# A hybrid decoder trunk on one core: row halves in the expert gather, and state-space sample products in half units

**Profiler page.** How to read it: one execution, slowest core, us unless ns; L and a number is a source line. 1 busy time by engine, 2 the same in 40 slices (tenths; PEclk the granted TensorE clock), 3 DMA queues, 4 the chain that set the end, 5 groups by cost and what they waited for, 6 DMA issues and landing times.

```text
span 1380.9 us, 19548 instructions
## 1 busy us (share of the span) xinstructions
PE 1270.5 (92%) x7946; PEld 742.3 (54%) x7946; DVE 570.7 (41%) x1304; ACT 284.3 (21%) x532; POOL 52.9 (4%) x43
## 2 busy tenths in 40 slices
PE   5988999988989999999799989999999799999995
PEld 2565777765544444444366656555566444444442
DVE  1534663554351322232554456676401612332224
ACT  2333223220121000000233242234100310000001
POOL 0000000000000000000000041132000000000000
PEclk9999999998999999999999999999999899999998
DMA  9503213478559999997623135413802499999970
GB/s 391 233 0 127 76 62 123 179 308 356 219 224 419 419 418 417 397 386 308 269 106 122 61 132 191 170 63 149 317 5 106 177 419 419 418 419 411 391 285 39
DMA packets 53134, 336.01 MB, mean 243 GB/s; under 512 B 5184, under 2 KB 5696, under 8 KB 15536
## 3 DMA queue, kind: packets, MB, share of 16 engines
q1 hardware_dynamic: 51664, 323.32, 58.4%
q0 software_dynamic: 1376, 11.36, 2.1%
HBM read 318.70 MB, written 15.96 MB: 242 GB/s over the span
## 4 chain that ended last, share of the span: by engine, by line
PE 82%; DVE 6%; DMA 3%; issue 3%; ACT 2%; POOL 2%; SPq 1%; DVEq 0%; ACTq 0%
PE bank L1290 24%; PE bank L698 24%; PE bank L1264 6%; PE bank L1215 5%; PE bank L1325 5%; PE bank L715 2%; PE bank L775 2%; DMA pool<-w_ada_in 2%; PE bank L1163 2%; DMA pool<-moe_w_up_in 1%; POOL pool L643 1%; PE bank L1147 1%; PE bank L746 1%; DVE x L2432 1%; POOL pool L641 1%
## 5 line engine op out<-in xcount | busy, mean ns | idle before, releaser
L698 PE MATMUL bank<-h,pool 128*128 128x320 f32 x1280 | 370.2, 448 | 10.6 <-ACT pool L1545 3.3
L1290 PE MATMUL bank<-pool 128*32 128x512 f32 (+1 forms) x2304 | 340.8, 594 | 12.2 <-PE bank L1290 6.7
L698 PEld LDWEIGHTS bank<-h,pool 128*128 128x128 f32 x1280 | 247.3, 196 | 127.4 <-issue 28.5
L1290 PEld LDWEIGHTS bank<-pool 128*32 128x32 f32 (+1 forms) x2304 | 106.7, 118 | 226.3 <-issue 213.1
L1264 PE MATMUL bank<-pool 128*128 128x128 f32 (+1 forms) x768 | 93.1, 279 | 2.5 <-issue 2.5
L1264 PEld LDWEIGHTS bank<-pool 128*128 128x128 f32 (+1 forms) x768 | 89.7, 193 | 4.7 <-issue 2.7
L1325 PE MATMUL bank<-pool 128*128 128x320 f32 x256 | 76.1, 441 | 9.2 <-PE bank L1290 6.7
L2432 DVE SCALAR_TENSOR_TENSOR x<-bank,mod,x 128x256 f32<-128x256 f32 x64 | 30.7, 480 | 107.6 <-PE bank L1325 107.6
L2432 DVE SCALAR_TENSOR_TENSOR x<-bank,pool,x 128x256 f32<-128x256 f32 x64 | 30.7, 480 | 107.2 <-PE bank L1325 107.0
L1325 PEld LDWEIGHTS bank<-pool 128*128 128x128 f32 x256 | 46.2, 189 | 50.7 <-issue 30.9
L1215 PE MATMUL bank<-pool 128*128 128x320 f32 x256 | 69.3, 433 | 0.3 <-PE bank L1215 0.3
(11 more groups left out here) (405 smaller groups left out, 1214.5 us busy)
## 6 DMA issues: line engine op xcount, KB each, us to landing
pool<-moe_w_gate_in SPq DMA_DIRECT2D x64, 1024.0 KB, 13.3
pool<-moe_w_up_in SPq DMA_DIRECT2D x64, 1024.0 KB, 15.7
pool<-moe_w_down_in SPq DMA_DIRECT2D x64, 1024.0 KB, 10.8
pool<-w_ada_in SPq DMA_DIRECT2D x48, 1024.0 KB, 8.5
pool<-ssd_w_in_in SPq DMA_DIRECT2D x20, 1024.0 KB, 7.0
pool<-ab_w_in_in SPq DMA_DIRECT2D x16, 1024.0 KB, 22.2
pool<-ssd_state_in SPq DMA_DIRECT2D x4, 2048.0 KB, 11.4
ssd_s_out<-pool SPq DMA_DIRECT2D x4, 2048.0 KB, 8.8
```

The source lines that it names most:

```text
L698: mm = pe.matmul(b[:, 0:T], ws[kk // 4][:, kk % 4, mt * P:(mt + 1) * P], rhs[:, kk * T:(kk + 1) * T], start=(kk == 0), stop=(kk == nk - 1))
L1290: mm = pe.matmul(b[at:at + w_, :], lhs(kk0 + kk)[:, at:at + w_], ws[e][:, o_:o_ + BANK], start=(first and kk == 0), stop=(last and kk == p ...
```

**Old kernel.**

- time, median of 3 runs: 1383.8 us (1382.0 to 1386.72)
- profiled execution, time and span: 1382.8 us, 1380.9 us
- PE (matmul) busy: 1270.5 us, 92%
- PE weight loads busy: 742.3 us, 54%
- VectorE (DVE) busy: 570.7 us, 41%
- ScalarE (ACT) busy: 284.3 us, 21%
- chain that ended last: PE 82%, DVE 6%, DMA 3%, issue 3%
- gather products (L1264) on the chain: 6%
- transfers: 336.01 MB, mean 243 GB/s, 419 GB/s in several slices of both expert stages

**Computes.**

```python
def _ssd_scan(x, dt, a, bm, cm, s0):          # per chunk
        y = jnp.einsum('btsgr,bsgrp->btgrp', cb[..., None] * seg * dtc[:, None], xc)
        y = y + jnp.einsum('btgn,bgrpn->btgrp', cc, s) * jnp.exp(cum)[..., None]
        x_end = xc * (jnp.exp(cum[:, -1:] - cum) * dtc)[..., None]
        s = jnp.exp(cum[:, -1])[..., None, None] * s + jnp.einsum('bsgn,bsgrp->bgrpn', bc, x_end)

def _moe(h, p, layer):
    scores = jax.nn.sigmoid((t @ p['router_w']).astype(jnp.float32))
    ...
    act = jax.nn.silu(jnp.einsum('td,edf->tef', t, p['moe_w_gate'][layer])) * jnp.einsum('td,edf->tef', t, p['moe_w_up'][layer])
    y = jnp.einsum('tef,efd->td', act * combine[..., None], p['moe_w_down'][layer])
```

**Change tried.** In the gather, the 64 sample rows are kept twice over the 128 partitions: the first four 128-column blocks of the sample tokens lie in partitions 0 to 63, the last four in partitions 64 to 127. The products of the two halves alternate, each into its own bank, on the two row halves of the array; before, all of them used partitions 0 to 63, one bank after the other. So that the one-hot matrix also stands in both halves, the router's scores of the sample tokens are computed twice (the second copy by a product over the last 64 tokens), the running count of chosen tokens uses a constant that counts within each half, and the ScalarE and VectorE instructions work on 128 partitions in place of 64.

In the state-space mixer the 8 sample products of a group are cut in two runs of four: one in the middle of the group's fourth unit (after its fourth product), one at its end. The outputs of the group move from the end of its fourth unit to the middle of the next unit. After the last unit, a conditioning product stands on each side of the last group's outputs.

```diff
@@ projections
+                            if kk == 3:
+                                for stage in amid.get(4 * _g + mt, []):
+                                    stage()
@@ ssd
                     pe.matmul(bank_for_dve()[:, :], CO1[:, (SX + SG + gi) * T + P:(SX + SG + gi) * T + PROMPT], S0, start=True, stop=True).then_inc(dve_full, 1)
+
+                def sample_states(gi, a_):
                     pe.wait_ge(masked_ready, gi + 1)
-                    for i in range(SEQS):
-                        a_, tile = divmod(i, 4)
+                    for tile in range(STRIPS):
                         rows_ = slice(tile * STRIP, (tile + 1) * STRIP)
                         pe.matmul(bank_for_dve()[:, :], BM[rows_, a_ * P:(a_ + 1) * P], XEND[rows_, 2 * BANK:3 * BANK],
                                   start=True, stop=True).then_inc(dve_full, 1)
...
                     at_unit(u + 2, states, gi)
-                    at_unit(u + 3, outputs_of, gi)
-                projections(h, DK, 10, bank_for_act, act_full, {}, after)
-                conditioning(COND_LAST)
+                    amid_unit(u + 3, sample_states, gi, 0)
+                    at_unit(u + 3, sample_states, gi, 1)
+                    if gi + 1 < SG:
+                        amid_unit(u + 4, outputs_of, gi)
+                projections(h, DK, 10, bank_for_act, act_full, {}, after, amid)
+                cond_product()
+                outputs_of(SG - 1)
+                cond_product()
+                cond_turn()
+                cond_turn()
                 norm_of_group(SG - 1)
@@ experts, TensorE
-                for c, (at, k_) in enumerate(tiles):
+                for c, at, k_ in ((0, 0, P), (1, P, P), (2, T - P, P), (2, PROMPT, C)):
                     mm = pe.matmul(b[0:k_, c * E:(c + 1) * E], HT[:, at:at + k_], MK("strip_sum"), start=True, stop=True)
...
-                pe.matmul(upto, MK("upto"), CHOSEN, start=True, stop=False)
+                pe.matmul(upto[:, 0:(TILES - 1) * E], MK("upto"), CHOSEN[:, 0:(TILES - 1) * E], start=True, stop=False)
+                pe.matmul(upto[:, (TILES - 1) * E:], MK("upto_twice"), CHOSEN[:, (TILES - 1) * E:], start=False, stop=False)
@@ gather
                     banks = [bank_for_act(), bank_for_act()]
-                    for first, last in ((0, TILES - 1), (TILES - 1, TILES)):
-                        for i, b in enumerate(banks):
-                            for q in range(4):
-                                kk = 4 * i + q
-                                for c in range(first, last):
-                                    k_ = tiles[c][1]
-                                    mm = pe.matmul(b[:, q * P:(q + 1) * P], HTOK[0:k_, c * D + kk * P:c * D + (kk + 1) * P], OH[0:k_, c * P:(c + 1) * P],
-                                                   start=(c == 0 and q == 0), stop=(c == TILES - 1 and q == 3))
-                            if last == TILES:
-                                mm.then_inc(act_full, 1)
+                    def rows_of(c, kk, r, b, q):
+                        return pe.matmul(b[:, q * P:(q + 1) * P], HTOK[r, c * D + kk * P:c * D + (kk + 1) * P], OH[r, c * P:(c + 1) * P],
+                                         start=(c == 0 and q == 0), stop=(c == TILES - 1 and q == 3))
+
+                    for i, b in enumerate(banks):
+                        for q in range(4):
+                            for c in range(TILES - 1):
+                                rows_of(c, 4 * i + q, slice(0, P), b, q)
+                    for q in range(4):
+                        both = [rows_of(TILES - 1, 4 * i + q, half(i), b, q) for i, b in enumerate(banks)]
+                    for mm in both:
+                        mm.then_inc(act_full, 1)
@@ experts, ScalarE
-                act.activation(SCORES[:, 0:2 * E], b[:, 0:2 * E], ACT.Sigmoid)
-                act.activation(SCORES[0:C, 2 * E:3 * E], b[0:C, 2 * E:3 * E], ACT.Sigmoid).then_inc(act_free, 1)
+                act.activation(SCORES, b[:, 0:TILES * E], ACT.Sigmoid).then_inc(act_free, 1)
...
-                        act.activation(HTOK[0:k_, c * D + i * BANK:c * D + (i + 1) * BANK], b[0:k_, :], ACT.Copy).then_inc(act_free, 1)
+                        r = slice(0, P) if c < TILES - 1 else half(i)
+                        act.activation(HTOK[r, c * D + i * BANK:c * D + (i + 1) * BANK], b[r, :], ACT.Copy).then_inc(act_free, 1)
@@ route, VectorE
-                step(dve.memset(SCORES[C:P, 2 * E:3 * E], 1.0))
```

More of the change, by code:

```diff
@@ L135 @@
 _at = 0
-for _name, _n in (("router", DK * STRIP), ("strip_sum", E), ("upto", P), ("before", EPG * EPG), ("tie", E), ("count", E),
+for _name, _n in (("router", DK * STRIP), ("strip_sum", E), ("upto", P), ("upto_twice", P), ("before", EPG * EPG), ("tie", E), ("count", E),
                   ("rank_slot", 2 * E), ("slots", P), ("slot_of_row", PASSES), ("pass_at", PASSES)):
@@ L689, in from_act, with projections @@
                 pe.wait_ge(pe_from_act, n.up(pe_from_act))
-            def projections(rhs, nk, groups, bank, full, between={}, after={}):
+            def projections(rhs, nk, groups, bank, full, between={}, after={}, amid={}):
                 for _g in range(groups):
@@ L1181, in outputs_of, with amid_unit @@
                         mm.then_inc(dve_full, 1)
-                after = {7: [decay_sums_of_tiles]}
+                after, amid = {7: [decay_sums_of_tiles]}, {}
                 def at_unit(u, stage, *args):
                     after.setdefault(u, []).append(lambda: stage(*args))
+                def amid_unit(u, stage, *args):
+                    amid.setdefault(u, []).append(lambda: stage(*args))
                 for gi in range(SG):
@@ L1234, in experts @@
                 b = bank_for_act()
-                for c, (at, k_) in enumerate(tiles):
+                for c, at, k_ in ((0, 0, P), (1, P, P), (2, T - P, P), (2, PROMPT, C)):
                     mm = pe.matmul(b[0:k_, c * E:(c + 1) * E], HT[:, at:at + k_], MK("strip_sum"), start=True, stop=True)
                 mm.then_inc(act_full, 1)
-                for at, k_ in tiles:
+                for c, (at, k_) in enumerate(tiles):
                     for k0 in (0, 4):
+                        first, rows_ = (T - P, P) if c == TILES - 1 and k0 else (at, k_)
                         b = bank_for_act()
                         for kk in range(k0, k0 + 4):
-                            mm = pe.transpose(b[0:k_, (kk - k0) * P:(kk - k0 + 1) * P], h[:, kk * T + at:kk * T + at + k_], ident)
+                            mm = pe.transpose(b[0:rows_, (kk - k0) * P:(kk - k0 + 1) * P], h[:, kk * T + first:kk * T + first + rows_], ident)
                         mm.then_inc(act_full, 1)
@@ L1744, in experts @@
                 for c in range(TILES):
-                    k_ = min(P, T - c * P)
                     for i in range(2):
                         b = bank()
-                        act.activation(HTOK[0:k_, c * D + i * BANK:c * D + (i + 1) * BANK], b[0:k_, :], ACT.Copy).then_inc(act_free, 1)
+                        r = slice(0, P) if c < TILES - 1 else half(i)
+                        act.activation(HTOK[r, c * D + i * BANK:c * D + (i + 1) * BANK], b[r, :], ACT.Copy).then_inc(act_free, 1)
                 banks_read()
@@ L2412, in slots_of_pass @@
                 for c in range(TILES):
-                    k_ = min(P, T - c * P)
                     at = 2 * TILES * p_ + c
-                    last = ts(OH[0:k_, c * P:(c + 1) * P], MK("slots", k_), PASS_ROW[0:k_, at:at + 1], None, ALU.is_equal)
+                    last = ts(OH[:, c * P:(c + 1) * P], MK("slots"), PASS_ROW[:, at:at + 1], None, ALU.is_equal)
                 step(last)
                 for c in range(TILES):
-                    k_ = min(P, T - c * P)
                     at = 2 * TILES * p_ + TILES + c
-                    oh = OH[0:k_, c * P:(c + 1) * P]
-                    last = stt(oh, MK("slots", k_), PASS_ROW[0:k_, at:at + 1], oh, ALU.is_equal, ALU.add)
+                    oh = OH[:, c * P:(c + 1) * P]
+                    last = stt(oh, MK("slots"), PASS_ROW[:, at:at + 1], oh, ALU.is_equal, ALU.add)
                 done(last, picks_ready)
@@ L2593, in _moe_consts @@
     each, other = np.meshgrid(np.arange(EPG), np.arange(EPG), indexing="ij")
+    half_, row = np.divmod(np.arange(P), C)
+    put("upto_twice", (half_[:, None] == half_[None, :]) & (row[:, None] <= row[None, :]))
     put("before", other < each)
```

**Effect.** New time over old: 0.9818, so faster.

The kernel takes 1358.4 us (median of 4 runs, 1356.9 to 1361.6) against 1383.6 us before: ratio 0.9818, 95% interval 0.9801 to 0.9835, 25 us less. The forecast was 1366 us, range 1357 to 1377. The profiled execution took 1358.9 us, its span is 1357.0 us.

The account below looks back on a forecast made before the run. The prediction took TensorE to set the end in the stages touched (82% of the chain of waits). Gathers 11 us plus mixer 10 us minus 3 us for the late state store gave 18 us less: 1366 us, range 1357 to 1377.

Parts of the forecast that it names:

- The gather's 64-row products on two row halves: Expert layers' gathers: 256 instructions fall from 128 to 77 ns, 13.1 us, of which 11 us were counted.
- the first gather of each layer: Expert layers: one gather in eight stands before the weights' first wait and may return nothing, leaving 11 of 13.1 us.
- The run of eight sample products, paced by VectorE: State-space mixer: two bursts of four find banks free; 3.0 us a group, busy time 22.0 to 12.0 us, 10 us less.
- Getting back: State-space mixer: re-entering the projections after the bursts costs 0.4 us more a group, within the 3.0 us a group.
- A sign of the clock: Mixer, burst's start to next projection: 4.75 us in the first group, 6.07 us in the second, read as VectorE's pace.
- The late state store: Mixer's end: last group's states ready later, so last state store and output weights queued behind it start later; costs 3 us.
- The pace of the weights: Expert stages: weights at 419 GB/s pace passes, late state store delays output projection 8 us; near 1389 us; slower: 0.04.

**Why the prediction was right, and where its terms were off.**

The forecast was 18 us less, 1366 us, with a range from 1357; measured were 25 us less, 1358.4 us, near the lower end of the range. The main cause of the measured 25 us: two stretches in which TensorE set the end were shortened by about 12 us each. With the gather's part alone the kernel took 1371.0 us, with the mixer's part alone 1371.3 us, against 1383.4 us before.

**The gather's 64-row products on two row halves.** The prediction took 77 ns for one instruction from another line of the kernel that already ran so, and 11 us in all. Right: it measured 73 ns (18.6 us over 256) and 12.4 us. With the banks alternated but all products on one row half, an instruction stayed at 128 ns and the kernel at 1387.0 us; so it is the halves working together. The Trainium skill, "TensorEngine Tiling (Array Packing)", Key Properties, says that different tiles of the array can load weights and multiply in parallel; the trace agrees (128 to 73 ns). The prediction wrote off the first gather of each layer because of the weights. That holds in the second layer, where the wait for weights is 19.7 us before and 19.8 us after. In the first layer 0.4 us were gained, and the rest of 0.88 us was lost because two evictions by ScalarE (1.07 us on the chain) now follow the gather, where one did before (0.61 us).

**The run of eight sample products, paced by VectorE.** The prediction cut it into two runs of 1.3 us, with 0.4 us a group for getting back into the projections, and let 10 us go. The mechanism was right: the four runs took 4.75, 6.07, 5.35 and 5.53 us, 21.7 us, and now take 8 x 1.13 = 9.0 us, 12.7 us less. Getting back, with the wait of 0.3 us ahead of each second run, cost 0.3 to 0.4 us in each of the first three groups, as what is left over of their windows. With the run of eight put back in the changed kernel, the time rose by 14.5 us, the clock behind it included. The Trainium skill, "TensorEngine Tiling (Array Packing)", PSUM Bottleneck, says that after a fourfold speedup by tiling the copies out of PSUM (the memory of the banks) may become the bottleneck; the trace agrees, with four products in 1.14 us and their four evictions in 2.48 us.

**The clock: the term that was missing.** The prediction had no price for what follows the run. In three of four groups the unit behind the run of eight took 6.85, 5.94 and 7.08 us, where the first group's took 4.52: 2.33 + 1.42 + 2.56 = 6.3 us more, at granted clocks of 0.65, 0.76 and 0.63, means between 1.2 and 2.4 GHz. Ahead of it TensorE had issued only as fast as VectorE freed banks. The longer runs themselves (6.07, 5.35 and 5.53 us against 4.75) hold some of the low clock too, at most 2.7 us of the 12.7. In the changed kernel the half unit between two runs takes 2.42 us in every group, at a clock of 1.00; with only the run of eight put back, the unit behind the second run took 6.62 us at 0.69 again. A sign of the clock stood in the rows before the prediction: 6.07 us for the same work as 4.75 us, and behind it seven instructions in 4.10 us where sixteen had taken 4.57. The prediction took the first for VectorE's pace and did not price the second. This is the largest part of why 1358 us came, and not 1366.

**The late state store.** The prediction took 3 us off because the last group's states, and the output weights queued behind them, come later. The size was met by luck, for the cause was wrong. The last group's runs and the clock behind them gave back 5.8 us, but its window fell by 2.8 us only, so 3.0 us were lost. But no weight was waited for: the output projection's products sat idle 0.3 us before, and 0.3 us after. Most of what was lost stands at the group's norm product. Before:

```profile
990.43 2.42 PE L1108 MATMUL bank<-pool,const 128*128 128x320 f32 x8 [0.69 <-ACT pool L1450]
```

After:

```profile
969.15 3.98 PE L1111 MATMUL bank<-pool,const 128*128 128x320 f32 x8 [1.94 <-ACT pool L1468]
```

One conditioning product in place of two now stands between the last outputs and this norm, so it waits 1.94 us, not 0.69, for the squares that VectorE and ScalarE have to finish, and it then runs at a granted clock of 0.60: 1.25 + 1.56 = 2.8 us. The wait goes with the changed end, the clock does not by itself. With the run of eight put back and the changed end kept, the wait was again 1.94 us, but the product took 2.42 us:

```profile
990.89 2.42 PE L1111 MATMUL bank<-pool,const 128*128 128x320 f32 x8 [1.94 <-ACT pool L1468]
```

What lowers the clock there stays open, and no other order was tried.

**The pace of the weights.** The strongest way to the other side was that transfers at 419 GB/s set the time of the passes and the late state store costs 8 us, for 1389 us. (With the gathers' gain gone and the mixer's 10 us kept, the prediction's own terms add up to 1382 us.) The transfers did not set the time: a pass fell from 32.84 to 31.95 us, by the whole 0.88 us of its gather (rounding aside), while the transfers of the first layer's passes rose from 396 to 407 GB/s.

**The sum.** The pieces read in the traces make 14.9 us in the mixer and 14 x 0.88 + 0.4 = 12.7 us in the gathers, 27.6 us; the two profiled executions differ by 23.9 us in span. So 3.7 us net were lost elsewhere. Two places at a lower granted clock stand out, for which the prediction had no term. From the second layer's router to the arrival of its first weights it took 42.1 us at a clock of 0.87, where it had taken 40.2 us at 0.92. This came in all three profiled kernels with the mixer's part, the one with the run of eight put back among them (41.7 to 42.1 us), and in none of the three without it (40.2 to 40.3 us). And 64 projection products ahead of the mixer's groups took 19.1 us at 0.91, where they had taken 17.4 us at 1.00. This came in all four profiled kernels whose gather was altered, also where only its order was, and in neither of the two others. Each is one execution, and the cause is not shown.

**What to carry to other kernels.**

Where short products of half height stand on the engine's path, keep the operand in both partition halves and alternate the halves, each into its own bank; alternating banks alone gave nothing here. A run of products that is paced by evictions can cost twice: the wait, and, in three of four groups here, a lower clock in the full-rate work behind it. Cut it so that each piece fits the free banks and lay full-rate work between. When the same instructions take longer in a later repetition, read the granted clock of that window before putting it down to waits.

**What the runs showed of the hardware.**

The clock can fall in a stretch that the profile marks as fully busy: the second group's run had TensorE busy in 6.00 of 6.00 us, and the granted clock fell to 0.83 in it and 0.65 in the unit behind it. It did so in the second, third and fourth group and not in the first, where a run of 4.75 us kept 1.00, and at the same places in every profiled kernel with the run of eight, the changed kernel with the run put back among them. The Trainium skill, "TensorE: Matmul & The Clock Gate", Part 1, says that the array is throttled by default and that activity releases it; the low clock behind a starved run agrees, but what in the run was too little is not shown here. Four products on the four row strips (32 rows, 512 columns each) take 1.14 us together; each of their eight instructions lasts about 0.6 us. A float32 matmul instruction over 64 rows and 128 columns costs 128 ns when all use the same row half, whether or not they alternate banks, and 73 ns when neighbours alternate the row halves and the banks; one over 128 rows costs about 120 ns.
